# Cache attention of a decode step: eight sequence rounds become three phases, and TensorE's steps are merged anew

## The chip, the core and the metric

The kernel runs as one program on one core of a Trainium2 chip. The metric is the device time of one execution in microseconds (us), the median of several. The core has TensorE (PE in the profile; its weight loads are PEld), VectorE (DVE), ScalarE (ACT), GpSimd (POOL) and SyncE (SP), which here only issues transfers. Every engine works through its own list of instructions in order, and the lists meet at semaphores. Weights and caches lie in HBM, tiles in SBUF (128 partitions), and matmuls write to eight PSUM banks of 128 x 512 floats.

## The reference, cut to what matters

One decoder layer serves a prompt of 256 tokens and 8 sample sequences of one token each. The mixer has 4 recurrent heads (HGRN2) and 8 attention heads (FoX) of width 64. A sample token attends to 2048 past rows, which lie in 16 pages of 128 rows, found through a page table, and to itself:

```
proj = rmsnorm(x) @ w_in                  # [q f i gate | q k v forget]
# sample token of sequence b, head h, past row s
s_past = (q . k_past[s]) / 8 + c_new + suffix[s]     # suffix: sum of later forget logs
s_new  = (q . k_new) / 8
p = softmax([s_past, s_new]);  o = p @ [v_past; v_new]
# prompt: causal attention with forget terms (8 heads), chunkwise recurrence (4 heads)
h += concat(norm(o_hgrn) * gate, norm(o_fox)) @ w_out
h += moe(rmsnorm(h))                      # top 4 of 32 experts
h += sigmoid(h @ w_ple_gate) * (p_emb @ w_ple);  y = rmsnorm(h)
```

All of it is float32. The 128 pages of keys and the 128 pages of values are 32 MB each (256 KB a page). The experts' weights are 12 MB for each of 32 experts, and experts that get more than 64 tokens run again as extra blocks (one such block here, so 33 in all).

## The kernel before

The kernel has a front part (everything up to the router) and the expert loop. All tokens stand as columns: `xT`, `uT` and `proj` hold 264 columns (256 of the prompt, 8 of the samples) by chunks of 128 features. A `ring` of 12 slots (128 x 2048 floats, 1 MB each) takes the weights of the input projection, then cache pages, then expert weights.

The input projection is cut into 7 blocks of 512 features, each into 4 quarters (`block_quarter`, 8 accumulating matmuls). Blocks 0 to 2 (FoX q, k, v) run first and alone; then come the forget logits, the transposes of k and v (`natural`), the suffix sums and their first uses. Everything else of the front part is one list, `STEPS`, which all engines follow in the same order; each engine runs those steps for which it has a function. The list is made of:

- halves of the quarters of blocks 3 to 6;
- the prompt's FoX heads: `fox_a` (scores on PE, row maximum on DVE, exponential on ACT), `fox_b` (normalizing on DVE, transposes on PE), `fox_c` (values on PE);
- the recurrence: `hgd_a`, `hgd_b` for the samples' states, then for each of four heads `hg_l`, `hg_a`, `hg_e`, `hg_b`, `hg_c`, `hg_d`;
- the first half of the output projection (`norm_a`, `norm_b`, `out_mm`, `out_add`);
- the cache attention. A round treats one sequence. Its keys come in 4 chunks of 4 pages (slots 0 to 3), its values in 4 chunks (slots 4 to 7). For each chunk, POOL multiplies the keys by a replica of q (`seq_k` on POOL, one instruction over 128 x 2048), and DVE sums over each head's 64 numbers (`seq_k` on DVE). After the fourth chunk follow maximum, exponential, values and output (`seq_max`, `seq_exp`, `seq_pv`, `seq_out`, `seq_sum`), one stage behind each of the next round's chunks.

The list gives each of the 32 chunk steps two places for other work:

```
for c_ in range(CK):
    if r_ < B:
        STEPS.append(("seq_k", r_, c_))
    for k in range(2):
        STEPS += HALVES.pop(0) if HALVES else []
        if HEADS:
            STEPS += HEADS.pop(0)
        if (c_, k) in TAIL and r_ and not False:
            STEPS.append((TAIL[c_, k], r_ - 1))
```

A key slot is free when DVE has summed its chunk (`k_land_used`); SP waits for that before it issues the chunk that takes the slot next. After the last round come `norm_a(1)`, `norm_b(1)` and the second half of the output projection, then the router and the selection of tokens. In the expert loop PE consumes slot after slot of weights (`up`, `down`), and SP refills each slot when PE has used it (`w_used`).

## Time and profile before

| what | us |
|---|---|
| median of 3 runs | 1592.76 (1585.08 to 1593.83) |
| the profiled execution, its own time | 1597.53 |
| its span in the profile | 1595.7 |
| PE busy, whole span | 1322.0 |
| DVE / ACT / POOL busy | 513.9 / 225.7 / 180.8 |

The page cuts the span into 40 equal slices of 39.9 us. `GB/s` is what the transfers moved in a slice. A window's clock is the mean of what was granted to TensorE, as a share of full speed (2.4 GHz; the lower level is 1.2 GHz). Times within the program are counted from the start of the span. A line such as L712 is a line of the kernel before as printed above.

### The profile page before, as it was taken

What the parts mean: (1) busy time and instruction counts of PE and PEld (TensorE: products, weight loads), DVE (VectorE), ACT (ScalarE), POOL (GpSimd) and SP (SyncE); (2) the same over time, 40 slices, a digit from 0 to 9 for tenths busy, and PEclk for the clock granted to TensorE, in tenths of its full rate; (3) what the DMA queues carried; (4) which work ended last, traced back from release to release, by engine and by line L of the source; (5) the groups of instructions that cost most, each with busy time, mean ns of one, the idle gap of its engine ahead of it and who ended that gap; (6) DMA issues with size and microseconds to landing.
All of it is one profiled execution on the core that took longest, in us unless ns stands there. A gap on an engine that the chain in (4) does not pass through costs nothing.

```text
span 1595.7 us, 18143 instructions
## 1 busy us (share of the span) xinstructions
PE 1322.0 (83%) x6517; PEld 637.4 (40%) x6517; DVE 513.9 (32%) x923; ACT 225.7 (14%) x447; POOL 180.8 (11%) x84
## 2 busy tenths in 40 slices
PE   7967778854578699998898898898898898898787
PEld 5734445532346434432332333333333333333346
DVE  2444456687865522111111111121121021021114
ACT  1211111121201301110110110110110110110111
POOL 4453242334410000000000000000000000000000
PEclk9978777655588789999999999999999999999899
DMA  9524455758476389999999999999999999999940
GB/s 325 177 100 147 163 174 190 230 200 307 133 267 234 134 352 418 414 418 418 416 418 419 416 418 419 416 418 418 417 418 419 417 417 419 417 418 418 417 187 28
DMA packets 130601, 516.64 MB, mean 324 GB/s; under 512 B 13489, under 2 KB 18402, under 8 KB 96674
## 3 DMA queue, kind: packets, MB, share of 16 engines
q1 hardware_dynamic: 121618, 502.74, 79.5%
q10 hardware_dynamic: 8800, 12.85, 2.4%
q8 instruction: 25, 0.41, 0.1%
q0 software_dynamic: 144, 0.52, 0.1%
q14 instruction: 14, 0.11, 0.0%
HBM read 511.54 MB, written 4.53 MB: 323 GB/s over the span
## 4 chain that ended last, share of the span: by engine, by line
PE 37%; DMA 24%; SPq 17%; DVE 15%; issue 4%; ACT 2%; DVEq 0%; ACTq 0%
DMA ring<-in_w_up_dram 23%; SPq L422 9%; SPq L426 7%; PE bank L967 7%; PE bank L998 6%; PE bank L618 6%; PE bank L712 2%; PE bank L1070 2%; PE bank L843 2%; DVE arena L1451 2%; DVE arena L1513 2%; PE bank L942 1%; PE bank L1020 1%; DVE ring L1557 1%; PE bank L585 1%
## 5 line engine op out<-in xcount | busy, mean ns | idle before, releaser
L967 PE MATMUL bank<-ring,proj 128*64 128x512 f32 x2112 | 491.3, 599 | 77.2 <-DMA ring<-in_w_up_dram 75.6
L967 PEld LDWEIGHTS bank<-ring,proj 128*64 128x64 f32 x2112 | 138.3, 136 | 423.6 <-DMA ring<-in_w_up_dram 217.7
L1776 DVE TENSOR_SCALAR arena<-bank 128x512 f32<-128x512 f32 x33 | 22.8, 692 | 775.7 <-PE bank L976 775.7
L998 PE MATMUL bank<-ring,arena 128*64 128x512 f32 x1056 | 239.7, 607 | 6.4 <-ACT arena L1304 6.4
L562 POOL TENSOR_TENSOR ring<-ring,arena 128x2048 f32<-128x2048 f32 x32 | 145.3, 4551 | 233.1 <-DMA ring<-in_cache_k_dram 221.5
L998 PEld LDWEIGHTS bank<-ring,arena 128*64 128x64 f32 x1056 | 74.2, 140 | 150.0 <-issue 141.6
L618 PE MATMUL bank<-uT,ring 128*128 128x264 f32 x448 | 128.0, 444 | 3.0 <-DVE uT L1377 3.0
L618 PEld LDWEIGHTS bank<-uT,ring 128*128 128x128 f32 x448 | 94.8, 219 | 38.5 <-issue 21.4
L1300 ACT ACTIVATE arena<-arena 128x512 f32<-128x512 f32 x33 | 20.8, 630 | 561.7 <-DVE arena L1776 561.7
L1451 DVE TENSOR_REDUCE arena<-ring 128x32 f32<-128x2048 f32 x32 | 72.9, 2278 | 18.6 <-POOL ring L562 18.1
L1020 PE MATMUL bank<-arena 128*128 128x264 f32 (+1 forms) x272 | 67.0, 393 | 2.6 <-ACT arena L1310 2.6
L942 PE MATMUL bank<-arena,proj 128*128 128x128 bf16 x816 | 59.7, 227 | 11.3 <-DVE arena L1755 11.3
L942 PEld LDWEIGHTS bank<-arena,proj 128*128 128x128 bf16 x816 | 54.6, 102 | 18.0 <-issue 10.3
L1786 DVE TENSOR_TENSOR xT<-xT,bank 128x264 f32<-128x264 f32 x136 | 51.7, 425 | 25.7 <-PE bank L1020 25.1
L1020 PEld LDWEIGHTS bank<-arena 128*128 128x128 f32 (+1 forms) x272 | 48.5, 190 | 17.4 <-issue 6.2
L1309 ACT ACTIVATE arena<-bank 64x512 f32<-64x512 f32 x33 | 19.5, 591 | 240.0 <-PE bank L998 240.0
L741 PE MATMUL bank<-ident,arena 128*128 128x128 f32 x24 | 6.8, 417 | 42.9 <-DVE arena L1522 42.9
L712 PE MATMUL bank<-ring,arena 128*32 128x512 f32 x256 | 41.7, 812 | 0.0
L984 PE MATMUL bank<-ident,arena 128*128 128x128 f32 x132 | 21.8, 290 | 18.5 <-DVE arena L1781 18.5
L843 PE MATMUL bank<-proj,ring 128*128 128x264 f32 x128 | 32.6, 405 | 2.6 <-DVE proj L1624 2.6
L944 PE MATMUL bank<-arena,proj 96*128 96x128 bf16 x136 | 31.1, 228 | 0.0
L1070 PE MATMUL bank<-xT,ring 128*128 128x264 f32 x128 | 29.7, 387 | 0.7 <-DVE small L1830 0.7
(338 smaller groups left out, 1113.0 us busy)
## 6 DMA issues: line engine op xcount, KB each, us to landing
ring<-in_w_up_dram SPq DMA_DIRECT2D x264, 1024.0 KB, 20.4
ring<-in_w_down_dram SPq DMA_DIRECT2D x132, 1024.0 KB, 23.7
ring<-in_cache_k_dram SPq DMA_DIRECT2D x128, 256.0 KB, 3.9
ring<-in_cache_v_dram SPq DMA_DIRECT2D x128, 256.0 KB, 4.3
ring<-in_w_in_dram SPq DMA_DIRECT2D x5, 2048.0 KB, 16.1
ring<-in_w_in_dram ACTq DMA_DIRECT2D x2, 2048.0 KB, 10.0
ring<-in_w_out_dram ACTq DMA_DIRECT2D x1, 4096.0 KB, 15.1
ring<-in_w_ple_gate_dram SPq DMA_DIRECT2D x2, 2048.0 KB, 9.8
```

The source lines that it names most:

```text
L422: sp.dma_start(ring[:, s, :], src).then_inc(S(f"w_land{s}"), 16)
L426: sp.dma_start(ring[:, s, :].rearrange("p (c n) -> p c n", c=2), src)\
L562: gp.tensor_tensor(kv, kv, qb[:, b % 2, :].unsqueeze(1).broadcast_to([P, CPG, 512]), ALU.mult)\
L618: last = mm(bank[q % 2][:, 0:NT], w_block(n)[:, c, m * P:(m + 1) * P], uT[:, c, :], start=c == 0, stop=c == KC - 1)
L712: m = mm(bank[4][CH * g:CH * g + CH, :], probs[:, c * CPG + g, :, :].rearrange("p r h -> p (r h)"), ring[:, CK + c, 512 * g:512 * g + 512] ...
L843: last = mm(bank[q % 2][:, 0:NT], w_out_sb[:, 4 * k + c, m_ * P:(m_ + 1) * P], heads(k)[:, c, :], start=c == 0, stop=c == 3)
L942: mm(out, u_parts[:, s, i, k * P:(k + 1) * P], slot_token[:, i, :], start=(i == 0 and s == 0), stop=False)
L967: last = mm(bank[q][64 * hf:64 * hf + 64, :], x_slots[:, k, 64 * u:64 * u + 64], ring[:, k, q * 1024 + hf * 512:q * 1024 + hf * 512 + 512] ...
L998: last = mm(bank[4][at:at + 64, :], hidden_T[:, (kk % 4) * P + (kk // 4) * 64:(kk % 4) * P + (kk // 4) * 64 + 64], ring[:, 8 + kk // 2, (k ...
L1020: last = mm(bank[SCATTER_BANKS[c % 4]][:, 0:NT], y_slots[r, c // 4, (c % 4) * P:(c % 4) * P + P], gates_T[r, c // 4, :], start=True, stop= ...
L1070: last = mm(bank[m_ % 2][:, 0:NT], w_gate[:, c, m_ * P:(m_ + 1) * P], xT[:, c, :], start=c == 0, stop=c == KC - 1)
L1451: last = dve.tensor_reduce(sc[:, 32 * c:32 * c + 32], ring[:, c, :].rearrange("p (a b) -> p a b", b=DH), AX.X, AD)
```

## The change

The cache attention no longer goes sequence by sequence. The keys of all 128 pages come first, through eight slots (6, 7, 0, 1, 2, 3, 4, 5); DVE collects the 1024 scores of each partition in one tile `sc`. One softmax follows for all sequences (`soft_max`, `soft_diag`, `soft_exp`, `soft_sum`, `soft_new`). Then the values come through the same eight slots, and PE sums them over all 16 pages in two PSUM banks, four sequences in each; the new token's own value is added there by a matmul. Two outputs (`v_out`) and one group of sums (`v_sum`) take the place of eight. POOL multiplies the keys page by page, four instructions over 128 x 512 in place of one over 128 x 2048.

The list `STEPS` is made in another way. Block 1 and all that stood ahead of the list are steps now. Each step of TensorE's work has an assumed cost, each step of the cache attention an assumed time; the second is put in where the running sum of the first reaches it. The FoX heads overlap: `fox_c` of a head, `fox_b` of the next and `fox_a` of the one after alternate with the halves. The k and v outputs leave by ACT's queue, and the split of the experts' bias on POOL comes after the keys. The order that results is shown behind the diff.

```diff
-    CK = 4
-    CPG = NPG // CK
+    CPG = 4
+    NCHUNK = NPAGE // CPG
+    PAGE_SLOTS = (6, 7, 0, 1, 2, 3, 4, 5)
+    NS = len(PAGE_SLOTS)
...
-        TAIL = {(0, 0): "seq_max", (1, 0): "seq_exp", (2, 0): "seq_pv", (3, 0): "seq_out", (3, 1): "seq_sum"}
+        for j in range(NCHUNK):
+            PAGES.append((TQ + 3.0 + MUL * (j + 1) + 2.5, "seq_k", j))
...
 # SP
-            pages(cache_k, 0, 0, "k_land", first=True)
-            pages(cache_v, CK, 0, "v_land", first=True)
...
-            with sp.Fori(1, B - 1) as b:
-                pages(cache_k, 0, b + 1, "k_land", (0, 1, 2))
-                pages(cache_v, CK, b, "v_land")
-                pages(cache_k, 0, b + 1, "k_land", (3,))
-            pages(cache_v, CK, B - 1, "v_land")
+            load_w_in(0)
+            load_w_in(1)
+            sp.wait_ge(S("page_in"), 64)
+            pages(cache_k, 0, 0, 0)
+            pages(cache_k, 0, 1, CPG)
+            load_w_in(2)
...
+            for c in range(2, NS):
+                pages(cache_k, 0, c, CPG * c, (S("pt_mm"), 4 * ((PAGE_SLOTS[c]) // 2) + 4))
+            with sp.Fori(1, NCHUNK // NS) as t:
+                for c in range(NS):
+                    pages(cache_k, 0, c, t * (NS * CPG) + c * CPG, (S("k_used"), t * NS + c - NS + 1))
+            for c in range(NS):
+                pages(cache_v, 32, c, CPG * c, (S("k_used"), NCHUNK - NS + c + 1))
+            sp.wait_ge(S("k_used"), NCHUNK)
+            sp.wait_ge(S("z_ok"), 1)
             for j in range(3):
                 load(b_up_rows[E * (j + 1):E * (j + 2), :], b_up[0], "bup_in")
+            with sp.Fori(1, NCHUNK // NS) as t:
+                for c in range(NS):
+                    pages(cache_v, 32, c, t * (NS * CPG) + c * CPG, (S("v_used"), t * NS + c - NS + 1))
...
 # POOL
+            for j in range(NCHUNK):
+                b, c = j // 4, j % NS
+                if j % 4 == 0:
+                    gp.wait_ge(S("qb_ok"), b + 1)
+                if j == LNEW_AT:
+                    new_forget_rows()
+                gp.wait_ge(S(f"page_land{c}"), 16 * CPG * (j // NS + 1))
+                for g_ in range(CPG):
+                    kv = ring[:, PAGE_SLOTS[c], 512 * g_:512 * g_ + 512]
+                    last = gp.tensor_tensor(kv, kv, qb[:, b % 2, :], ALU.mult)
+                last.then_inc(S("k_mul"), 1)
...
 # PE
+            def soft_new():
+                pe.wait_ge(S("qb_ok"), B)
+                for i in range(2):
+                    mm(bank[V_BANKS[i]][:, :], new_T[:, i, :], v_rows[0:B, 2, :], start=True, stop=False,
+                       skip_group_check=True)
+            def seq_v(j):
+                i, g, c = j // NPG, j % NPG, j % NS
+                pe.wait_ge(S(f"page_land{c}"), 16 * CPG * ((NCHUNK + j) // NS + 1))
+                for k in range(CPG):
+                    m = mm(bank[V_BANKS[i]][32 * k:32 * k + FH, :], scores[:, 4 * i + k, g, :],
+                           ring[:, PAGE_SLOTS[c], 512 * k:512 * k + 512], start=False, stop=g == NPG - 1,
+                           tile_position=(0, 32 * k), skip_group_check=True)
+                m.then_inc(S("v_used"), 1)
...
 # DVE
+            def seq_k(j):
+                dve.wait_ge(S("k_mul"), j + 1)
+                dve.tensor_reduce(sc[:, 32 * j:32 * j + 32],
+                                  ring[:, PAGE_SLOTS[j % NS], :].rearrange("p (a b) -> p a b", b=DH), AX.X, AD)\
+                    .then_inc(S("k_used"), 1)
+            def soft_max():
+                dve.wait_ge(S("k_used"), NCHUNK)
...
+                d(STT(sc.rearrange("p (q h) -> p q h", h=FH), sc.rearrange("p (q h) -> p q h", h=FH), -SCALE,
+                      suffix_T.rearrange("p h q -> p q h"), M, AD))
+                d(dve.tensor_reduce(mx, scores.rearrange("p b g h -> p b h g"), AX.X, ALU.max))
+                replicas(mx)
+            def v_out(i):
+                dve.wait_ge(S("v_used"), NPG * (i + 1))
+                if i == 0:
+                    dve.wait_ge(S("pool_stage"), AT["bup_ok"])
+                STT(of[:, i, :], bank[(4, 2)[i]][:, :], rl[:, i:i + 1], ofm, M, M).then_inc(S("of_ok"), 1)
```

PE, the prompt's FoX heads, one head of the kernel before: four instructions of `fox_a` (L731, L733), halves of the input projection (L618), `fox_b` (L741) and `fox_c` (L751 to L753).

```order
L731 MATMUL bank<-proj 128x256
L733 MATMUL bank<-rt,masks 128x256
L618 MATMUL bank<-uT,ring 128x264 x4
L741 MATMUL bank<-ident,arena 128x128 x3
L618 MATMUL bank<-uT,ring 128x264 x4
L751 MATMUL bank<-arena,rows 64x128
```

PE, the same place in the changed kernel: `fox_a` is L829 and L831, a half L690, `fox_c` L849 to L851, a replica of q L762, `fox_b` L839.

```order
L829 MATMUL bank<-proj 128x256
L831 MATMUL bank<-rt,masks 128x256
L690 MATMUL bank<-uT,ring 128x264 x4
L849 MATMUL bank<-arena,rows 64x128
L850 MATMUL bank<-arena,rows 64x128
L851 MATMUL bank<-arena,rows 64x128
L690 MATMUL bank<-uT,ring 128x264 x8
L762 MATMUL bank<-sq,masks 128x512
L839 MATMUL bank<-ident,arena 128x128 x3
```

Between `fox_a` of a head and its `fox_b` there now stand two or three halves and `fox_c` of the head before, where one half stood.

DVE, ahead of the first FoX head, kernel before: the scan that ends the forget logits (L1415), the product for the new score (L1416), q's rows (L1419), copies of k and v (L1427), forget rows (L1435 to L1439), and then the first key chunk (L1451).

```order
L1415 SCALAR_TENSOR_TENSOR rt<-arena,rt 8x256
L1416 TENSOR_TENSOR small<-proj 128x32
L1419 COPY sq<-bank 8x512
L1427 COPY rows<-bank 128x512 x2
...
L1436 COPY c_rows<-bank 128x16
L1438 COPY arena<-small 8x1024
L1439 TENSOR_SCALAR rt<-rt 8x256
L1451 TENSOR_REDUCE arena<-ring 128x32
L1509 TENSOR_SCALAR arena<-bank,c_rows 128x128
```

DVE, the same place in the changed kernel: the scan is L1535, key chunks are L1568, forget rows L1558 to L1562, the product L1540, copies L1550. The two chunks of the second row are chunks 5 and 6.

```order
L1535 SCALAR_TENSOR_TENSOR rt<-arena,rt 8x256
L1568 TENSOR_REDUCE arena<-ring 128x32 x2
L1558 COPY small<-bank 128x8 x2
L1558 COPY small<-bank 8x8
L1559 COPY c_rows<-bank 128x16
L1561 COPY arena<-small 8x1024
L1562 TENSOR_SCALAR rt<-rt 8x256
L1540 TENSOR_TENSOR small<-proj 128x32
L1550 COPY rows<-bank 128x512
L1568 TENSOR_REDUCE arena<-ring 128x32
```

Key chunks 0 to 6 now stand ahead of the forget rows and of the product, and chunks 7 to 10 ahead of the first head.

PE, a head of the recurrence, kernel before: `hg_b` (L794, L798), parts of a round's softmax (L701, L704), `hg_c` (L809), `hg_d` (L818, L823), and a whole round of values (L712, 16 matmuls).

```order
L794 MATMUL bank<-arena 128x128 x2
L798 MATMUL bank<-ident,arena 128x128 x2
L701 MATMUL bank<-small,ones 128x8
L704 MATMUL bank<-rows,masks 128x512
L809 MATMUL bank<-hi_rows,arena 128x128 x8
L818 MATMUL bank<-arena,hi_rows 128x128
L823 MATMUL bank<-arena 128x32 x3
...
L712 MATMUL bank<-ring,arena 32x512 x16
```

PE, the first head of the recurrence in the changed kernel: values are L805 (4 matmuls a chunk), `hg_b` is L891 and L895, `hg_c` L906, `hg_d` L915 and L920.

```order
L796 MATMUL bank<-rows,arena 128x512 x2
L875 MATMUL bank<-proj,ring 128x1 x8
L805 MATMUL bank<-ring,arena 8x512 x12
L891 MATMUL bank<-arena 128x128 x2
L895 MATMUL bank<-ident,arena 128x128 x2
L805 MATMUL bank<-ring,arena 8x512 x4
L906 MATMUL bank<-hi_rows,arena 128x128 x8
L805 MATMUL bank<-ring,arena 8x512 x8
L915 MATMUL bank<-arena,hi_rows 128x128
```

All 32 value chunks now stand inside the four recurrent heads and just behind them, some 8 to a head.

## Rows read from the trace of the kernel before

**Rows 1.** The page, 40 slices: GB/s that the transfers moved.

```profile
GB/s 325 177 100 147 163 174 190 230 200 307 133 267 234 134 352 418 414 418 418 416 418 419 416 418 419 416 418 418 417 418 419 417 417 419 417 418 418 417 187 28
```

**Rows 2.** Windows: length; PE, PEld, DVE, ACT, POOL busy; clock, transfer share, GB/s.

```profile
96.00:256.00 160.00, 112.33 (x423) 71.01 (x422) 89.47 (x136) 24.52 (x67) 65.52 (x15) 0.76 0.47 160
312.00:423.00 111.00, 56.10 (x273) 36.37 (x273) 89.09 (x126) 24.89 (x48) 46.19 (x11) 0.56 0.67 232
580.00:686.00 106.00, 103.55 (x576) 42.92 (x574) 19.73 (x42) 13.93 (x26) 0.00 (x0) 1.00 1.02 417
686.00:1546.00 860.00, 755.32 (x3981) 289.16 (x3978) 138.95 (x296) 99.91 (x187) 0.00 (x0) 0.99 1.00 412
```

**Rows 3.** Chain that ended last, in order of time: start, length, what.

```profile
548.78 13.95 PE bank L967 x64
```

**Rows 4.** Longest waits: SP's queue; then all engines, 96 to 256 us.

```profile
SPq L395 <- DVE arena L1451: 193.6, 23, 16.8
...
PE bank L741 <- DVE arena L1522: 42.9, 7, 14.2
```

**Rows 5.** Groups by line and shape: count, busy us, mean ns, idle before.

```profile
L562 POOL TENSOR_TENSOR ring<-ring,arena 128x2048 f32<-128x2048 f32 x32 | 145.3, 4551 | 233.1 <-DMA ring<-in_cache_k_dram 221.5 <-ACT arena L1147 11.7
L1451 DVE TENSOR_REDUCE arena<-ring 128x32 f32<-128x2048 f32 x32 | 72.9, 2278 | 18.6 <-POOL ring L562 18.1 <-DVE arena L1600 0.2
L484 POOL TENSOR_SCALAR_AFFINE_SELECT expert_rows<-expert_rows 128x32 f32<-128x32 f32 x3 | 0.8, 258 | 0.4
```

**Rows 6.** Timeline, 36 to 92 us: start, length, instructions, idle before.

```profile
55.69 14.51 PE L618 MATMUL bank<-uT,ring 128*128 128x264 f32 x64
...
88.83 1.09 PE L689 MATMUL bank<-sq,masks 8*128 8x512 f32 x2 [0.73 <-issue]
```

**Rows 7.** Timeline, one FoX head of the prompt.

```profile
122.79 0.48 PE L731 MATMUL bank<-proj 64*128 64x128 f32 x2
124.86 2.05 PE L618 MATMUL bank<-uT,ring 128*128 128x264 f32 x8
125.75 2.22 DVE L1513 TENSOR_TENSOR arena<-arena,cmask 128x128 f32<-128x128 f32 x2
131.72 0.90 PE L741 MATMUL bank<-ident,arena 128*128 128x128 f32 x3 [4.81 <-DVE arena L1522]
138.12 0.48 PE L731 MATMUL bank<-proj 64*128 64x128 f32 x2
```

**Rows 8.** Timeline, GpSimd and VectorE together.

```profile
90.63 22.44 POOL L562 TENSOR_TENSOR ring<-ring,arena 128x2048 f32<-128x2048 f32 x5 [11.67 <-ACT arena L1147]
99.64 9.08 DVE L1513 TENSOR_TENSOR arena<-arena,cmask 128x128 f32<-128x128 f32 x2
```

**Rows 9.** Timeline, a sample's state, then one recurrent head.

```profile
273.11 0.69 DVE L1557 TENSOR_TENSOR ring<-ring,arena 128x512 f32<-128x512 f32 x1
402.80 1.28 ACT L1221 ACT_TABLE_LOAD   x1
408.73 4.14 DVE L1471 TENSOR_TENSOR small<-small,snew 128x1 f32<-128x1 f32 x1
415.82 3.00 DVE L1600 SCALAR_TENSOR_TENSOR arena<-arena,bank 128x128 f32<-128x128 f32 x8
```

**Rows 10.** Timeline, pages of values, their matmuls, norms, output projection.

```profile
385.69 9.51 SPq L395 DMA_DIRECT2D ring<-in_cache_v_dram  x16
433.19 6.77 DVE L1618 RECIPROCAL arena<-arena 128x264 f32<-128x264 f32 x4
462.67 2.05 PE L843 MATMUL bank<-proj,ring 128*128 128x264 f32 x8
474.42 6.02 PE L712 MATMUL bank<-ring,arena 128*32 128x512 f32 x32
485.60 3.89 PE L831 MATMUL bank<-arena,pair_ones 128*128 128x264 f32 x8 [0.48 <-ACT hi_rows L1248]
```

**Rows 11.** The page, transfers: KB each, median us from issue to landing.

```profile
ring<-in_cache_k_dram SPq DMA_DIRECT2D x128, 256.0 KB, 3.9
```

More of the change, by code:

```diff
@@ L336, in hybrid_layer_kernel, with work @@
-        assert not HEADS and not HALVES
+        QUARTER, TQ = 3.6, 38.0
+        WORK = []
+        def work(cost, *step):
+            WORK.append((cost, step))
+        work(0.6, "q_nat")
+        for m in range(4):
+            work(QUARTER, "block", 1, m)
+        work(3.7, "ff_mm")
+        work(QUARTER / 2, "block", 2, 0, 0)
+        work(QUARTER / 2, "block", 2, 0, 1)
+        work(0.0, "ff_a")
+        work(QUARTER, "block", 2, 1)
+        work(0.0, "ff_b")
+        work(QUARTER, "block", 2, 2)
@@ new lines, in hybrid_layer_kernel @@
+        FOX = []
+        for t in range(FH + 2):
+            FOX += [[("fox_c", t - 2)] if t >= 2 else [], [("fox_b", t - 1)] if 1 <= t <= FH else [],
+                    [("fox_a", t)] if t < FH else []]
+        COST = {"fox_a": 2.2, "fox_b": 0.9, "fox_c": 1.3}
+        n_half = len(HALVES)
+        for k, piece in enumerate(FOX):
+            while HALVES and len(HALVES) > n_half - round((k + 1) * n_half / len(FOX)):
+                half = HALVES.pop(0)
+                work(*half)
+                if half[1:] == ("block", 4, 3, 1):
+                    work(0.0, "gates")
+                if half[1:] == ("block", 5, 3, 1):
+                    work(3.0, "hi_nat")
+                if half[1:] == ("block", 6, 3, 1):
+                    work(0.0, "out_gate")
+            for st in piece:
+                work(COST[st[0]], *st)
@@ new lines, in hybrid_layer_kernel @@
+        assert not HALVES
+        for p, b in zip("aabababb", (0, 2, 0, 4, 2, 6, 4, 6)):
+            work(2.0 if p == "a" else 3.0, f"hgd_{p}", b)
+        work(0.0, "hg_l", 0)
+        for h in range(HH):
+            for p, cost in zip("aebcd", (2.0, 4.0, 3.0, 5.0, 4.0)):
+                work(cost, f"hg_{p}", h)
+                if p == "c" and h < HH - 1:
+                    work(0.0, "hg_l", h + 1)
+                if p == "d" and h == 1:
+                    work(0.0, "w_out")
+        work(3.0, "norm_a", 0)
@@ L338, in run @@
+        PAGES.sort(key=lambda e: e[0])
+        STEPS, now = [("block", 0, m) for m in range(4)], TQ
+        for cost, step in WORK:
+            while PAGES and PAGES[0][0] <= now:
+                STEPS.append(PAGES.pop(0)[1:])
+            STEPS.append(step)
+            now += cost
+            if step == ("q_nat",):
+                STEPS += [("seq_q", 0), ("seq_q", 1)]
+        STEPS += [e[1:] for e in PAGES]
+        LNEW_AT = 10
         def run(parts):
@@ L722, in seq_sum, with v_sum @@
+            def v_sum():
+                pe.wait_ge(S("of_ok"), 2)
+                for i in range(2):
+                    for c in range(FC):
+                        m = mm(bank[3][:, 264 + 8 * c + 4 * i:268 + 8 * c + 4 * i], of[:, i, c * P:(c + 1) * P],
+                               own_rows[:, 0, 0:4], start=True, stop=True)
                 m.then_inc(S("fo_mm"), 1)
@@ L1634, in _ @@
                  "out_add": out_add})
[L1636 removed]
+            dve.wait_ge(S("fo_ev"), 1)
             norm_a(1)
```

581 lines of the change are left out of this document (292 added, 289 removed).

## The prediction

> **What bounds the kernel now.** I read the slices first [rows 1]. From the 16th slice to the 38th the transfers stand at 414 to 419 GB/s; ahead of that, to about 550 us, they move half as much. The windows say it closer [rows 2]: from 580 to 1546 us the transfers are busy all the time at 412 to 417 GB/s. The expert loop, which begins at 548.78 [rows 3], moves 33 blocks of 12 slots of 1.049 MB, 415 MB; at 417 GB/s that is 996 us, and 549 + 996 is 1545, its end. So the loop is bound by transfers, the change leaves it alone, and its end moves with its beginning. The question is only when the front part ends.
>
> The front part waits on the key slots. SP stood 193.6 us for DVE to free one [rows 4]; POOL worked 145.3 us on the keys but stood 221.5 us for pages [rows 5]. DVE's sum of a chunk costs 2.28 us [rows 5], but it stands in line behind pieces of heads, which wait for TensorE, and TensorE waits for DVE: 42.9 us over seven FoX heads in one line alone [rows 4]. Neither is busy all the time: from 96 to 256 us PE 112 and DVE 89 of 160 us, from 312 to 423 PE 56 and DVE 89 of 111 [rows 2]. The time lies in turns between engines, with four slots too few to bridge them.
>
> **The change, worked through in order of time.** I follow TensorE until its second `norm_a`, which began at 485.60 [rows 10]; the 63 us from there to the expert loop [rows 3] keep their instructions.
>
> *Until the first FoX head.* Block 2 ended at 70.2 [rows 6]. The replicas of q for two sequences now stand ahead of block 1, a third one inside block 2. Each is a matmul of 1.09 us [rows 6]; with the turns to ACT and DVE between I take 5.6 us for the three: block 2 ends near 76. Only then may SP issue chunk 6 into slot 4, which holds block 2's weights. Four pages take 2.4 us to issue (9.51 for 16) [rows 10] and 3.9 to land [rows 11]: 82. The multiply takes 4.55 and the sum 2.28 [rows 5]: 89. Behind that sum, in DVE's line, stand the forget rows and the product, and behind these TensorE's new score, transposes and suffix sums. They need chunk 9 as well, since POOL masks the forget rows after it: 82 plus four multiplies is 100, the mask some 2 more (estimate). The suffix sums are six matmuls of the same width, 1.09 each [rows 6], then come three halves of 2.05 [rows 7] and a replica: 102 + 6.5 + 6.2 + 1.1, less a little that overlaps, is 115. The first head started at 96 before [rows 2], so this piece loses 19 us.
>
> *The FoX heads.* One head lasted 15.33 us (122.79 to 138.12), of which TensorE waited 4.81 for DVE [rows 7]; its own work is 10.5. From 124.86, where the scores were ready, to 131.72 is a chain of 6.86 us on DVE and ACT with one key sum inside. Now TensorE has a half more and another head's `fox_c` to do in that time, 2.05 + 1.2 (estimate): the wait falls to 1.6 and the head to 12.1.
>
> What speaks against this is POOL. Where POOL multiplied without pause, each of two DVE operations with two SBUF inputs took 4.5 us, 9.08 for both [rows 8]: they ended with POOL's instructions, not on their own time. POOL will now be at work nearly all the time, but in pieces a quarter as long: 4.55 / 4 = 1.14 us a page. Nothing shows an instruction of this form; the small one of 0.258 us [rows 5] bounds what a start costs, so a page lies between 1.14 and 1.40. Five of DVE's instructions in a head are of the kinds that waited. If each waits half a page, 2.9 us in place of the 1.6 that are in the chain already, a head takes 13.4; no wait at all gives 10.5, a whole page each 16.2. I take 13.4, since an instruction meets the other at a chance moment.
>
> The Trainium skill has this as a rule: "GPSIMD Engine Reference", section "1. Specifications", says that GpSimd shares its SBUF interfaces with VectorE and collides with VectorE instructions that have two SBUF inputs or run in a 2-port mode. The trace agrees, with 4.5 us a time. By the rule taken at its worst, every one of the five waiting out a whole page, the eight heads would take 23 us more and the kernel would end near 1502 instead of 1478.
>
> There are eight heads and a third of one for the end of the last: 8.3 x 13.4 = 111. The transposes for the recurrence and the gates' four more operations come in between, 7 (estimate). The heads end at 115 + 118 = 233 (before: 256). Key chunks keep pace: 56 us of start and slot waits plus 32 x 4.55 is 202, well ahead of the last sum, which DVE's line puts behind the last head. So POOL's cost is hidden here, up to 5.4 us a chunk.
>
> *States and softmax.* DVE updates eight states with three operations of 0.69 each [rows 9], 16.6. The softmax makes five passes over 1024 numbers, at the sum's pace of 2.28 for 2048 [rows 5] 1.14 each, 5.7, and about a dozen small operations, 4; two key sums 4.6; four turns through TensorE or ACT 4 more (estimates). That is 35: 268. TensorE's matmuls of this stage lie beside it. What is gone are eight rounds of such small steps.
>
> *Recurrence and values.* From the exponentials' table load to the end of `hg_c` a head took 402.80 to 418.82, 16.0 us, with 4.14 lost to POOL's port [rows 9]. That loss goes, as the keys are done. Added are `hg_a`'s five operations ahead (at most 0.69 each as in rows 9, 2.1 taken) and one or two chunks of values between `hg_b` and `hg_c`, 1.5 us each (6.02 for four) [rows 10]: 16.4, four heads 66. POOL's bias split, 16 us long, falls into the first head: 4 more. The values themselves: eight chunks lie ready, 24 follow at 2.4 us of issue each, 58, and w_out's 4 MB on the same engines take 10: 68 plus 4 to land. Both lines end at 338 to 340; I take 340.
>
> *To the second norm.* The first norm's square roots and reciprocals are a chain of 6.77 plus about 5 [rows 10]: 352. Eight steps of 2.05 [rows 10] are 16.4, the turn 1.6: 370.
>
> **Sum.** 485.6 - 370 = 115.6 us less. The profiled execution took 1597.53, which gives 1482; it lay 4.8 above the median of the runs, 1592.76, so the forecast is 1478. By pieces the gain is -19 until the heads, +42 in them, and the rest, 93, in states, recurrence and the tail, where the eight rounds were threaded in.
>
> For the range I vary what is unknown. Downwards: no port waits (24), no in-order wait for chunk 9 (10), heads of the recurrence 2 shorter (8): 1436. Upwards: whole port waits (23), values late by 10, softmax turns 6, first head 7 later: 1524.
>
> **The rivals.**
>
> *TensorE's own work sets the pace* (no engine waits for another). The key pages come early enough and heads take 10.5 as above; the suffix sums start at block 2's end plus small steps. Then 1436 or less. For it speaks that POOL and SP have slack; against it that each line is in order and that DVE's share of a head, two sums and about 3.5 us of its own, is 8 of 10.5 us.
>
> *The clock.* At 56 of 111 us busy the granted clock was 0.56, at 112 of 160 it was 0.76 [rows 2]; at 1.2 GHz a half costs twice 1.81 (14.51 / 8) [rows 6], not 2.05. If the heads fall to that level, three halves cost 4.7 more each head, 39 us, and the projection 12: about 1530. Against it: TensorE would be busy 10.5 of 13.4 us, more than in the window at 0.76.
>
> *Slower: POOL's pages.* If a page costs far more than its share of 4.55, the keys set the end. They end at 56 + 32 c for c us a chunk; up to c = 5.4 this is hidden, from there each us costs 32. The gain of 115 is used up at c = 9.0, 2.25 us a page; at 2.5 us the kernel takes about 1625. The rows bound a page at 1.40, which speaks against it.
>
> *The gain does not reach the end.* If the expert loop could not keep 417 GB/s from its earlier start, or its first weights came late, part of it is given back and the time stays near 1590. Against it: slots 0 to 7 are requested as before, ahead of the router's work.
>
> **How the numbers follow.** My forecast, a gain of 80 to 150, gets 0.70; TensorE's pace 0.12; the clock, or small mishaps of the same size, 0.13; no gain at the end 0.02; the pages 0.03. The range 1436 to 1525 holds most of the first and parts of its neighbours, 8 in 10. Two kernels that differ by under 0.5% (8 us) can't be told apart here. Faster 0.95, same 0.02, slower 0.03.
>
> **What would show it.** In the changed kernel's profile the first `fox_a` should stand near 115 and DVE wait for chunk 6 just ahead of it; heads should follow each other by 13 to 14 us; POOL's pages should take 1.1 to 1.4, their idle time should be for DVE's sums, not for transfers; the last key sum near 235, the first value matmul near 268, the second `norm_a` near 370, the first expert matmul near 433, and the loop should run at 417 GB/s as before. A page over 1.7 us, heads over 17 us, or value matmuls that wait for pages for more than 15 us in sum would make it wrong.

## The result, and the profile after

The changed kernel took 1549.06 us, median of four runs (1552.22, 1554.51, 1545.9, 1528.87); the kernel before, 1590.63 beside it. The ratio is 0.967 (95% interval 0.956 to 0.977). It counts only runs within 1.5% of the fastest of a kernel, so it lies a little under the ratio of the two medians, 0.974. The forecast was 1478 us, range 1436 to 1525: the sign was right, and of the 115 us foretold about 42 came.

Six more runs of the same kernel, taken with the experiments, gave 1557.52, 1530.65, 1552.11, 1553.88, 1554.62 and 1556.17. So there are two groups: two of ten at 1529 to 1531, eight at 1546 to 1558. The first profile (1552.22 us, span 1550.5) belongs to the upper one.

Behind the start of the expert loop nothing is lost. The timeline's rows of its first matmuls (start, length, instructions, idle time before) and the windows (busy time of PE, PEld, DVE, ACT, POOL; granted clock; transfer share; GB/s):

```profile
443.32 2.05 PE L928 MATMUL bank<-arena,pair_ones 128*128 128x264 f32 x8 [0.48 <-ACT hi_rows L1357]
503.94 13.95 PE L1066 MATMUL bank<-ring,proj 128*64 128x512 f32 x64 [0.69 <-ACT proj L1399]
...
540.00:640.00 100.00, 97.56 (x548) 40.93 (x546) 19.73 (x42) 12.74 (x24) 0.00 (x0) 1.00 1.02 417
640.00:1500.00 860.00, 754.57 (x3981) 288.05 (x3978) 138.18 (x294) 99.84 (x187) 0.00 (x0) 0.99 1.01 413
```

The loop begins at 503.94 instead of 548.78 [rows 3], 44.8 us earlier, and the span ends 45.2 us earlier (1550.5 against 1595.7); the transfers keep 413 to 417 GB/s as before [rows 2]. What is missing is missing in front of it: the second `norm_a` stands at 443.3 (485.6 before [rows 10]), where 370 was foretold.

The wait that stands out is this. GpSimd's pages and VectorE's mask line in the timeline, and TensorE behind them:

```profile
107.16 44.05 POOL L623 TENSOR_TENSOR ring<-ring,arena 128x512 f32<-128x512 f32 x36 [0.19 <-POOL arena L550]
122.30 0.47 DVE L1631 TENSOR_SCALAR arena<-bank,c_rows 128x256 f32<-128x256 f32 x1
122.81 28.87 DVE L1634 TENSOR_TENSOR arena<-arena,cmask 128x128 f32<-128x128 f32 x2
151.72 0.29 DVE L1635 TENSOR_REDUCE small<-arena 128x1 f32<-128x128 f32 x1
155.44 0.90 PE L839 MATMUL bank<-ident,arena 128*128 128x128 f32 x3 [29.68 <-DVE arena L1643]
```

VectorE's addition of the causal mask lasted 28.87 us for two; the line's view gives 0.29 us for the shortest and 28.55 for the longest of 16. It ended when GpSimd's run of 36 pages ended, at 151.2. In the kernel before the same line took 9.08 for two beside GpSimd [rows 8].

It is the only such wait in this profile. Here 33 of VectorE's instructions with their operands in SBUF (reductions and small reciprocals not counted) began inside a run of pages; the other 32 were done within 2.3 us, 30 of them while the run went on, in runs of 16 pages too:

```profile
200.80 21.06 POOL L623 TENSOR_TENSOR ring<-ring,arena 128x512 f32<-128x512 f32 x16 [6.34 <-ACT arena L1255]
205.22 4.52 DVE L1649 TENSOR_SCALAR proj<-proj,small 128x264 f32<-128x264 f32 x4 [3.62 <-ACT proj L1295]
213.88 1.85 DVE L1634 TENSOR_TENSOR arena<-arena,cmask 128x128 f32<-128x128 f32 x2
```

Three rows of the groups and of the waits tell the rest:

```profile
L623 POOL TENSOR_TENSOR ring<-ring,arena 128x512 f32<-128x512 f32 x128 | 159.7, 1283 | 66.9 <-ACT arena L1255 41.9 <-DMA ring<-in_cache_k_dram 24.8 <-POOL arena L550 0.2
...
PE bank L839 <- DVE arena L1643: 51.4, 6, 29.7
...
PE bank L805 <- DMA ring<-in_cache_v_dram: 22.6, 10, 5.8
```

A page costs 1.28 us, between the bounds 1.14 and 1.40 (4.55 for four before [rows 5]). TensorE waits 51.4 us for the heads' rows (42.9 before [rows 4]), 29.7 of it once, and its value products wait 22.6 us for pages. Last, the stage from the key sums to the values:

```profile
271.88 1.98 PE L866 MATMUL bank<-hi_rows,masks 8*128 8x512 f32 x4
286.24 2.29 DVE L1568 TENSOR_REDUCE arena<-ring 128x32 f32<-128x2048 f32 x1
293.53 3.78 PE L866 MATMUL bank<-hi_rows,masks 8*128 8x512 f32 x4
309.20 4.40 POOL L628 CAST masks<-arena 32x2048 bf16<-32x2048 f32 x2 [57.30 <-DMA arena<-in_b_up_dram]
314.18 3.92 DVE L1605 TENSOR_TENSOR arena<-arena,small 128x16 f32<-128x16 f32 x1
332.00 4.19 PE L805 MATMUL bank<-ring,arena 128*8 128x512 f32 x24
...
288.00:332.00 44.00, 24.68 (x72) 16.03 (x72) 24.58 (x31) 1.52 (x3) 16.65 (x6) 0.50 0.14 42
332.00:418.00 86.00, 56.81 (x417) 21.80 (x416) 33.71 (x82) 24.08 (x42) 0.00 (x0) 0.80 1.04 377
```

From the end of the last key sum (288.5) to the first value product (332.0) are 43.5 us, in which the transfers stand nearly still, 42 GB/s. From 309.2 on GpSimd's split of the bias (L628) stands beside it, and VectorE's product of 16 columns lasts 3.92 us there (L1605). TensorE's granted clock from 288 to 332 is 0.50, its lower level (1.2 GHz), and the same four matmuls take 3.78 us that took 1.98 before it fell. From the first to the last value product (418.3) are 86 us, in which the transfers are busy throughout, at 377 GB/s.

### The profile page after: what moved, and what is told of

Its sections match the earlier page's. It is cut to its first block, busy times and chain, and to the rows that moved or that the text cites. A ratio compares the mean times of both kernels' runs of the same rounds, so it can differ in the third digit from the quotient of the medians.

```text
span 1550.5 us, 17913 instructions
## 1 busy us (share of the span) xinstructions
PE 1273.3 (82%) x6429; PEld 602.3 (39%) x6429; DVE 473.3 (31%) x814; ACT 217.4 (14%) x426; POOL 196.8 (13%) x183
## 4 chain that ended last, share of the span: by engine, by line
PE 37%; DMA 24%; SPq 21%; DVE 11%; issue 3%; ACT 2%; POOL 1%; DVEq 0%; ACTq 0%; POOLq 0%
DMA ring<-in_w_up_dram 23%; SPq L484 10%; PE bank L1066 7%; PE bank L1097 7%; SPq L488 7%; PE bank L690 6%; PE bank L1041 3%; DVE arena L1634 2%; SPq L452 2%; PE bank L940 2%; PE bank L1169 2%; DVE arena L1568 1%; POOL ring L623 1%; PE bank L657 1%; ACT proj L1399 1%
## 5 line engine op out<-in xcount | busy, mean ns | idle before, releaser
L623 POOL TENSOR_TENSOR ring<-ring,arena 128x512 f32<-128x512 f32 x128 | 159.7, 1283 | 66.9 <-ACT arena L1255 41.9
L690 PE MATMUL bank<-uT,ring 128*128 128x264 f32 x448 | 117.7, 419 | 3.8 <-DVE uT L1487 3.0
L690 PEld LDWEIGHTS bank<-uT,ring 128*128 128x128 f32 x448 | 89.4, 205 | 28.9 <-issue 12.1
L1568 DVE TENSOR_REDUCE arena<-ring 128x32 f32<-128x2048 f32 x32 | 72.6, 2277 | 18.9 <-POOL ring L623 18.6
L1911 DVE TENSOR_TENSOR xT<-xT,bank 128x264 f32<-128x264 f32 x136 | 51.7, 425 | 24.7 <-PE bank L1119 24.1
L805 PE MATMUL bank<-ring,arena 128*8 128x512 f32 x256 | 38.7, 707 | 22.6 <-DMA ring<-in_cache_v_dram 22.6
L1119 PEld LDWEIGHTS bank<-arena 128*128 128x128 f32 (+1 forms) x272 | 48.5, 190 | 17.4 <-issue 6.2
L1419 ACT ACTIVATE arena<-bank 64x512 f32<-64x512 f32 x33 | 19.5, 591 | 239.1 <-PE bank L1097 239.1
L839 PE MATMUL bank<-ident,arena 128*128 128x128 f32 x24 | 5.4, 347 | 51.4 <-DVE arena L1643 51.4
L1634 DVE TENSOR_TENSOR arena<-arena,cmask 128x128 f32<-128x128 f32 x16 | 38.1, 2378 | 0.5
```

What stands on the lines that cost most here:

```text
L623: last = gp.tensor_tensor(kv, kv, qb[:, b % 2, :], ALU.mult)
L690: last = mm(bank[q % 2][:, 0:NT], w_block(n)[:, c, m * P:(m + 1) * P], uT[:, c, :], start=c == 0, stop=c == KC - 1)
L1119: last = mm(bank[SCATTER_BANKS[c % 4]][:, 0:NT], y_slots[r, c // 4, (c % 4) * P:(c % 4) * P + P], gates_T[r, c // 4, :], start=True, stop= ...
L1568: dve.tensor_reduce(sc[:, 32 * j:32 * j + 32], ring[:, PAGE_SLOTS[j % NS], :].rearrange("p (a b) -> p a b", b=DH), AX.X, AD)\
L1634: d(TT(z_, z_, cmask[:, :], AD))
L1911: TT(xT[:, c, :], xT[:, c, :], bank[(5, 6, 7, 2)[c % 4]][:, 0:NT], AD).then_inc(S("y_add"), 1)
```

## The experiments

Two questions were put: what keeps VectorE out for 28 us, and what sets the stages behind the heads. Theory A says that a run of back-to-back GpSimd instructions keeps out a VectorE instruction that needs their common port; B, that the later stages decide the end whatever the heads do.

### The changed kernel again

> The changed kernel as it is, timed again, to see whether one long wait of VectorE is in every execution. Theory A (held out): an addition of VectorE with two SBUF operands (fox_a's causal mask) is kept out for as long as GpSimd multiplies pages back to back; whether that happens is chance, so the times fall in two groups some 20 to 25 us apart (about 1529 and about 1552), and a profile of about 1550 has one instruction of that line above 20 us while one of about 1529 has none above 5 us. Theory B (the later stage decides): the second half, the pages of values with w_out's 4 MB on the queues, sets the loop's start whatever happened in the heads; then the times have one group and a profile without the long wait is no faster than 1545.

Median 1554.25 us, five runs of 1552 to 1558 and one of 1530.65. The profile (1557.52) has the wait again, in the same head, with the same length of run on GpSimd:

```profile
109.24 44.05 POOL L623 TENSOR_TENSOR ring<-ring,arena 128x512 f32<-128x512 f32 x36 [0.19 <-POOL arena L550]
129.35 24.41 DVE L1634 TENSOR_TENSOR arena<-arena,cmask 128x128 f32<-128x128 f32 x2
```

It began 20.1 us into the run, in the first profile 15.7, and ended with the run all the same, at 153.8 against 153.3. So the wait has no length of its own; its end is the run's. That the runs near 1530 are those without it is likely, but no profile caught one.

### Whole chunks on GpSimd

```diff
-                for g_ in range(CPG):
-                    kv = ring[:, PAGE_SLOTS[c], 512 * g_:512 * g_ + 512]
-                    last = gp.tensor_tensor(kv, kv, qb[:, b % 2, :], ALU.mult)
+                kv = ring[:, PAGE_SLOTS[c], :].rearrange("p (g n) -> p g n", n=512)
+                gp.tensor_tensor(kv, kv, qb[:, b % 2, :].unsqueeze(1).broadcast_to([P, CPG, 512]), ALU.mult)
```

> Only edit: GpSimd multiplies a chunk of four pages in one instruction again, with q broadcast over the pages, 32 instructions of about 4.5 us in place of 128 of about 1.25 us. Theory A (held out by a run of short instructions): no instruction of fox_a's mask line lasts over 9.5 us, as before the change; each of the heads pays one or two waits of 2 to 4.5 us, so the heads are not shorter than before the change, about 1530 us (1515 to 1545). Theory B (the later stage decides): 1545 to 1555. Theory C (the length of the multiply is what heads pay, as the prediction had it): slower than the changed kernel, 1560 to 1580, since a head then waits 4.5 us where it waited 1.3.

1557.43 us (1553.6 to 1561.3; ratio to before 0.979, 0.976 to 0.982). The place of the long wait in this kernel's timeline:

```profile
107.93 40.38 POOL L622 TENSOR_TENSOR ring<-ring,arena 128x2048 f32<-128x2048 f32 x9 [0.19 <-POOL arena L550]
132.88 6.60 DVE L1633 TENSOR_TENSOR arena<-arena,cmask 128x128 f32<-128x128 f32 x2
140.16 3.70 DVE L1636 TENSOR_SCALAR small<-small 128x2 f32<-128x2 f32 x1
```

Here VectorE does get in between two of nine back-to-back instructions, after 4.7 us at most, also with a negation of two columns that needs 0.17. All three theories miss with the time: A's 1515 to 1545 is passed by 12, C's "slower than the changed kernel" holds by 3 us against 1554.25, inside the spread. From the first to the last `fox_a` are 131.0 us, in the two profiles of the changed kernel 135.8 and 135.9: chunks cost many waits of 2 to 4.7 us, pages one of 24 to 28, and the sum is nearly the same.

### At most two chunks ahead

```diff
                 gp.wait_ge(S(f"page_land{c}"), 16 * CPG * (j // NS + 1))
+                if j >= 2:
+                    gp.wait_ge(S("k_used"), j - 2 + 1)
```

> Only edit: before it multiplies chunk j, GpSimd also waits until VectorE has summed chunk j-2, so a run of back-to-back pages is at most two chunks, about 10 us. Theory A: the longest instruction of fox_a's mask line is 6 to 11 us instead of 28.5, and the time falls by 10 to 20, to 1529 to 1539, less what GpSimd now loses by waiting for VectorE. Theory B: 1545 to 1555. Theory C: as B, since no multiply gets shorter or longer.

1533.1 us, six runs of 1530.4 to 1536.2 (ratio 0.964, 0.961 to 0.967). The longest instruction of the mask line was 1.25 us, not the 6 to 11 expected, and the upper group is gone. That is A's time, by a better way than A said: GpSimd's run now ended, at 123.2, before the head came. The two heads that follow took 13.2 and 13.3 us (`fox_a` at 125.6, 138.8, 152.1), which is the 13.4 of the forecast. Behind the heads everything is as long as before: 43.5 us from the last key sum (270.9) to the first value product (314.35), 86 to the last one. B falls: what the heads gained arrived at the end.

### The mask on TensorE

```diff
+                    z = a + n - P
+                    mm(bank[6][:, z:z + P], ident[:, :], cmask[:, :], start=False, stop=False, skip_group_check=True)
...
-                for z_ in (logit_p[:, 0:P], logit_p[:, 2 * P:3 * P]):
-                    d(TT(z_, z_, cmask[:, :], AD))
```

> Edit of the changed kernel: fox_a's causal mask is added by TensorE in PSUM (one product of ident with cmask in each of the two row tiles), so VectorE's two additions with two SBUF operands are gone from each head; its other steps stay. Theory A (an addition of two SBUF operands is kept out by a run of short GpSimd instructions): no VectorE instruction from 115 to 280 us lasts over 5 us, the last key sum ends at about 258 to 268 instead of 288, no run is near 1552, and the time is 1525 (1518 to 1533). Theory A2 (any VectorE step without a PSUM operand can be kept out, the small ones too, as the 2-column negation was for 4.2 us in the kernel with whole chunks): the long wait moves to the negation or to the normalising, and some runs stay at 1545 to 1557. Theory B (later stages decide): 1545 to 1552.

1554.49 us (1552.3 to 1557.5). The two-operand additions are gone; the wait is not:

```profile
106.45 44.07 POOL L623 TENSOR_TENSOR ring<-ring,arena 128x512 f32<-128x512 f32 x36 [0.19 <-POOL arena L550]
122.94 0.29 DVE L1635 TENSOR_REDUCE small<-arena 128x1 f32<-128x128 f32 x1
123.59 26.96 DVE L1637 TENSOR_SCALAR small<-small 128x2 f32<-128x2 f32 x1
```

A falls in its first form and A2 holds: the next instruction that needs the port, a negation of two columns, waits 26.96 us, again to the run's end (150.5). Just ahead of it a reduction with one SBUF input ran at its usual 0.29, and those that read PSUM at 0.35 and 0.47. The Trainium skill, page "SBUF — State Buffer", section "Who interferes with whom", sorts them the same way: a reduction never contends, two SBUF inputs or a 2-port mode (copies, `tensor_scalar`) do. It also says that whoever issues first holds the pair "for the whole instruction"; here the wait was for the rest of a run, past the ends of 23 pages, so as a bound on one wait that sentence does not hold in this trace. For the other seven heads it does: their negations took 1.04 us at most.

### A drain every four pages

```diff
+                if j:
+                    gp.wait_ge(S("k_mul"), j)
                 for g_ in range(CPG):
```

> Edit of the changed kernel: before each chunk GpSimd waits for its own last page of the chunk before (its multiply's end), so its run of pages drains every four pages and then goes on; it waits for no other engine. Theory A2 (an instruction of VectorE with both operands in SBUF is kept out while GpSimd runs back to back, whatever that instruction is): a drain lets it in, no VectorE instruction of the heads lasts over 5.5 us, all runs are in one group, 1528 (1520 to 1536). Theory A3 (what let it in with the lag was not the drain but that GpSimd stood for microseconds): the wait of 24 to 29 us stays and most runs are at 1545 to 1558.

1532.85 us, all four runs between 1531.6 and 1535.2 (ratio 0.964, 0.960 to 0.969). GpSimd waits for nothing but its own last page:

```profile
117.25 20.38 POOL L625 TENSOR_TENSOR ring<-ring,arena 128x512 f32<-128x512 f32 x16 [0.17 <-POOL ring L625]
127.21 1.63 DVE L1636 TENSOR_TENSOR arena<-arena,cmask 128x128 f32<-128x128 f32 x2
137.80 20.47 POOL L625 TENSOR_TENSOR ring<-ring,arena 128x512 f32<-128x512 f32 x16 [0.17 <-POOL ring L625]
```

The mask came 10 us into the first row's pages, just as a chunk of four ended, and took 1.63 us for two, the second beside the next chunk. A3, that GpSimd must stand for microseconds, falls: with 0.17 us of drain at each chunk's end no such instruction lasted over 2.3 us. GpSimd had its last page at 232.2, near the 235 that the forecast gave to the last key sum; but that sum ended at 268.9, since VectorE comes to it behind the last head and four state updates.

### At most four chunks ahead

The edit is that of two chunks ahead, with 4 in place of 2.

> Edit of the changed kernel: as the lag of two chunks (1533.1 us), but four: a run of back-to-back pages can be at most about four chunks, 20 us. Theory A2: the longest VectorE instruction of the heads can be 10 to 20 us, between the 1.4 of the lag of two and the 28.5 of the changed kernel, and the time is 1535 (1525 to 1545). Theory A4 (the long wait has another cause than the run's length): as the changed kernel, 24 to 29 us and 1545 to 1557, or as the lag of two.

1538.32 us (1534.8 to 1538.8), within A2's range for the time.

```profile
106.75 24.53 POOL L625 TENSOR_TENSOR ring<-ring,arena 128x512 f32<-128x512 f32 x20 [0.25 <-POOL arena L550]
122.35 9.41 DVE L1636 TENSOR_TENSOR arena<-arena,cmask 128x128 f32<-128x128 f32 x2
```

The run is 24.5 us instead of 44, ends at 131.3, and the two additions with it, at 131.8. With runs of 15, 25 and 44 us the two additions took 0.6 (behind the run), 9.4 and 24 to 29: how long this one wait lasts goes by what is left of the run. A2's 10 to 20 us were missed by little.

### w_out later

The base from here on is the kernel with two chunks ahead (1533.1 us).

```diff
-                if p == "d" and h == 1:
+                if p == "d" and h == 3:
                     work(0.0, "w_out")
```

> Edit of the kernel with the lag of two chunks (1533.1 us): w_out's 4 MB load is issued after the fourth recurrence head instead of the second, so that most value pages have landed before it. Theory D (transfers set the value stage, which took 86.1 us from the first to the last value product in all four profiles so far, whenever it began): the stage falls to 76 to 80 us and the time to 1524 (1520 to 1528). Theory F (the recurrence heads, in order with the value products on TensorE, set it): 84 to 87 us and 1531 to 1535. Theory H (the first output products then wait for w_out): 1533 to 1541.

1542.12 us (1539.4 to 1546.7). The value products now take 76.7 us (311.3 to 388.0) instead of 86, so transfers set that stage, as D said; but the projection pays, as H said, more than it gains (1542 is 1 us above H's range):

```profile
379.93 0.52 ACTq L1319 DMA_DIRECT2D ring<-in_w_out_dram  x1
412.55 6.57 PE L942 MATMUL bank<-proj,ring 128*128 128x264 f32 x16 [22.67 <-DMA ring<-in_w_out_dram]
```

TensorE waits 22.67 us for the 4 MB. They were never hidden: they cost 9.4 us among the values, or 23 behind them.

### State updates behind the softmax

```diff
+        late = [("hgd_a", 4), ("hgd_b", 2), ("hgd_a", 6), ("hgd_b", 4), ("hgd_b", 6)]
+        STEPS = [s for s in STEPS if s not in late]
+        at = STEPS.index(("seq_v", 0)) + 1
+        STEPS[at:at] = late
```

> Edit of the kernel with the lag of two chunks (1533.1 us): of the state updates, those that stood between the softmax's steps (hgd_a 4, hgd_b 2, hgd_a 6, hgd_b 4, hgd_b 6) come behind the first value products in the written order of all engines. It takes 43.5 us from the last key sum's end to the first value product in all four profiles. Theory D (after that transfers set the value stage): the 43.5 become 24 to 30, the value stage stays at 84 to 88, the time is 1517 (1512 to 1523). Theory F (the state updates and the recurrence are one chain with nothing to spare): the value stage grows by what the softmax stage loses, 1530 to 1536.

1524.56 us (1522.3 to 1527.2; ratio 0.961, 0.957 to 0.965), between the theories. From the last key sum to the first value product it is 17.4 us instead of 43.5: the softmax itself needs no more, and 26 us were state updates threaded through it. Of these, 18 come back: the value stage grows to 104.3, because I put the updates between the first and the second value chunk, where no slot comes free:

```profile
285.00:306.00 21.00, 20.20 (x68) 13.05 (x64) 15.08 (x13) 0.20 (x1) 13.86 (x5) 0.50 0.16 51
306.00:389.00 83.00, 56.51 (x412) 22.95 (x408) 33.88 (x82) 23.88 (x41) 0.00 (x0) 0.80 1.04 379
```

For 21 us the transfers move 51 GB/s; then the usual 83 us at 379.

### The bias split early

`b_up` is loaded behind the fourth input block, and its three-way split is moved:

```diff
+                if j == 4:
...
+                    split_bias(32, 32)
+                    split_bias(64, 64)
...
+                if j == 6:
...
+                    split_bias(64, 64)
...
```

> Edit of the kernel with the lag of two chunks (1533.1 us): the three-way split of b_up (about 16.8 us of GpSimd) stands before the multiplies of chunks 4 and 6, where GpSimd waits for pages, instead of beside the softmax; b_up's three loads are issued with w_in's. Theory G (GpSimd's split delays VectorE beside the softmax: 3.92 us for a 16-column product, 2.26 for a 0.69 us update): the 43.5 us from the last key sum to the first value product become 36 to 39 and the time 1528 (1523 to 1533). Theory F (the chain of TensorE's state products at the lower clock sets that stage): 42 to 44 and 1531 to 1537, or slower by the 2 to 7 us that the keys may start later.

1533.41 us (1532.3 to 1538.4), no difference. Both expectations were half right: the 43.5 us became 37.1, as G said, so the split beside the softmax costs 6.4; and the first head came at 133.4 instead of 125.6, 7.8 later. The first waits of GpSimd were no free place.

### Value chunks first, w_out in halves

All of the softmax, then eight value chunks, then state updates and recurrence with one chunk behind each step; `w_out`'s first half is loaded right after the last input block:

```diff
+        STEPS = STEPS[:at] + [("soft_max",), ("soft_diag",), ("soft_exp",), ("soft_sum",), ("soft_new",)]
+        STEPS += [("seq_v", j) for j in range(8)]
+        j, steps = 8, 0
+        for s in rest_:
+            STEPS.append(s)
+            if s[0] != "hg_l" and j < NCHUNK:
+                STEPS.append(("seq_v", j))
...
+        STEPS.insert(STEPS.index(("out_gate",)) + 1, ("w_out", 0))
```

> Edit of the kernel with the lag of two chunks (1533.1 us): all state updates left at the softmax and the recurrence come behind the first eight value chunks in the written order, then one value chunk behind each of their steps; w_out is loaded in two halves, the half that the first projection reads right after the last input block (ring slots 10 and 11), the other after the recurrence. Theory D (transfers set the value stage: 86.1 us with w_out in it, 76.7 without, and 104 with the state updates between its first and second chunk, when only 59 GB/s were moved): from the last key sum to the first value product 17 to 18 us, the value stage 64 to 76 us, the loop starts at 440 to 455 and the time is 1498 (1488 to 1508). Theory F (the states and the recurrence on TensorE and VectorE are the longer chain): the last recurrence head ends 95 or more us after the first value product, 1510 to 1524.

1512.27 us (1507.3 to 1513.8; ratio to before 0.950, 0.946 to 0.954): the best version, 21 us under its base and 37 under the changed kernel's first median. The time is 4 us outside D's range and inside F's, but F's mark, a recurrence that ends 95 us or more behind the first value product, missed: it is 88. The windows of the softmax and of the value stage, and the end of the recurrence in the timeline:

```profile
265.00:283.00 18.00, 6.97 (x16) 3.39 (x16) 10.58 (x18) 1.47 (x3) 2.46 (x2) 0.50 0.36 102
283.00:366.00 83.00, 71.86 (x448) 31.97 (x447) 35.31 (x82) 20.60 (x36) 13.58 (x5) 0.73 1.00 369
...
369.22 0.49 PE L932 MATMUL bank<-arena,hi_rows 128*128 128x128 f32 x2 [2.18 <-DVE arena L1740]
373.18 3.89 PE L945 MATMUL bank<-arena,ones 128*128 128x264 f32 x8 [1.76 <-DVE arena L1751]
```

The values take 82.8 us, not 64 to 76, with the transfers busy throughout; the recurrence ends 5 us behind them, at 371. Both lines are nearly equally long now.

### Key sums and softmax before the last head's end

On that kernel: the self-wait in place of the lag, the last eight key sums and the softmax between the last two heads' steps, all state updates behind.

```diff
+        sums = {("block", 5, 3, 0): (24, 25), ("hi_nat",): (26, 27), ("fox_b", 6): (28, 29), ("block", 6, 1, 0): (30, 31)}
+        soft = {("fox_b", 7): "soft_max", ("block", 6, 2, 0): "soft_diag", ("fox_c", 7): "soft_exp",
+                ("block", 6, 3, 0): "soft_sum", ("out_gate",): "soft_new"}
```

> Edit of the kernel with the value chunks first (1512.3 us), two things: GpSimd waits for its own last page before each chunk in place of the lag of two chunks; and the last eight key sums and the five softmax steps stand in the written order between the steps of the last two heads, ahead of all state updates, instead of behind the first of them. Theory I (with the self-wait GpSimd had its last page at 232, but the last key sum ended at 269, since VectorE came to it only behind the last head, the output gate and two state updates): the last key sum ends at 238 to 248, the first value product is at 252 to 266 instead of 283, and the time is 1492 (1482 to 1500). Theory J (VectorE and TensorE are full up to there, so what moves forward moves the heads back by as much): first value product at 272 or later, 1503 to 1513.

1519.22 us (1515.5 to 1520.1), 7 slower. I's marks were missed by little: the last key sum ended at 248.5, and the first value product came at 268.3, 15 us earlier than in the base. But the time went the other way, further than J said. The last `fox_a` moved from 227.8 to 239.6, the state updates began at 275, and the first `norm_a` stood at 381.2 instead of 373.2: the states and the recurrence were the longer line, and they had been moved back.

### The split ahead of the first page

The loads of `b_up` behind the first two input blocks, the split of the previous sections ahead of the log-forget gather.

> Edit of the kernel with the sums first: b_up's three-way split stands before GpSimd's first page, where it waits from about 24 to 42 us for q's first replica; b_up is loaded behind the first two input blocks. Theory G (the split beside the softmax and the state updates keeps VectorE out: a 0.69 us update took 2.26 and 3.95 there): 4 to 7 us less than the kernel with the sums first, if the heads do not begin over 2 us later. Theory K (the transfers at the start are the bound there, and 0.8 MB more at 400 GB/s, or a late first page, cost 2 to 8 us): no less than it, or up to 4 us more.

1524.13 us (1516.4 to 1527.7), 5 more than its base, as K said, and 1 past its bound. The first head began at 132.0 instead of 120.5.

## Why the prediction was wrong, step by step

The profiled run of the changed kernel is 73 us behind the forecast at the second `norm_a` (443.3 against 370). By its own steps:

- **Until the first head**: 115 foretold, 119.9 measured, 126.4 in the second profile. The chain through chunk 6 and the forget rows was read rightly; 5 us.
- **The FoX heads: the step that failed.** It let each of five instructions wait half a page, "since an instruction meets the other at a chance moment", and took a whole page each as the worst. The page's price was right (1.28 us), and a wait of at most about a page is what 32 of 33 such instructions met in the first profile. As a bound on every one it failed: [rows 8] had shown VectorE let in at the end of an instruction of 4.5 us, and no row stood for a long run of short ones. With 36 pages queued back to back one instruction waited 24.1 and 28.5 us in the two profiles, to the end of the run. From the first to the last `fox_a` are 135.8 us against 100.8 (7 x 13.4 and 7 for gates and transposes): 35 late, 26.5 of it in the first head, which took 39.9 instead of 13.4. In the kernel with two chunks ahead the same stretch takes 107.5: five of its seven heads took 13.2 to 15.6, so the head's price nearly held, and the two with gates or transposes in them 19.7 and 17.8, some 11 us for what was put at 7. In times the wait is worth some 20 us, 1553 (median of the ten runs) against 1533.
- **States and softmax**: from the last `fox_a` to the first value product 76.4 us, against 52.2 by the forecast. The softmax alone is short (17.4 us in two experiments). What was mis-sized is the rest: TensorE's matmuls "lie beside it", it said, but they stand in one written order with the softmax at a granted clock of 0.50, and four of them take 3.78 us in place of 1.98. The bias split, 4 us in the forecast and put into the recurrence, falls here and costs 6.4.
- **Recurrence and values**: 86 us against 72. The two lines were taken as equally long, and both were mis-sized. A recurrent head was put at 16.4; the first three follow each other by 13.1 and 13.5, until value pages are missing. The transfers are the longer line: 2.4 us a chunk is SP's time to issue four pages, which would be 437 GB/s, more than the loop ever gets; measured are 377 in a stage that also writes the states and loads `w_out`. The 22.6 us that value products wait are above the 15 that the prediction named as its own refutation.
- **To the loop**: 25 us from the last value product to the second `norm_a` against 30, 60.6 from there to the loop against 63, and the loop's end moved with its start. These held.

Sum: 5 + 35 + 24 + 14 - 5 = 73. Of the rivals, the clock was named for the heads. It came there only in part: 0.50 from 156 to 164 us, behind TensorE's wait of 29.7 us, where a half took 3.73 us, and 0.84 over the whole of 156 to 264. POOL's pages were named too, by their price; the harm came from their order. The prediction's time for whole page waits, "near 1502", is 1478 + 23 = 1501 by its own numbers.

What stays open is why these instructions did not get in at any of 20 and 24 page ends in the two profiles, where the 32 others in the first one got in within 2.3 us. The traces show one difference. The four that waited to the run's end (the changed kernel twice, the mask on TensorE, four chunks ahead) were each the first of their kind in the run, 15.6 to 20.1 us after its start. All others in the twelve profiles with page-wise multiplies, 387, came within 10 us of the run's start or of the one before them. No run varies this alone, so it is not shown to be the cause; beside whole chunks such a first one got in 25 us after the start. It also stays open whether the two runs near 1530 are those without the wait.

## What to carry to other kernels

Splitting a long GpSimd instruction into short ones made most of VectorE's waits shorter here, and one in a long unbroken run much longer. So give such a run breaks: let GpSimd wait for its own last instruction every few microseconds, which cost 0.17 us a time, and look in the trace for one outlier in a line's durations, not for its mean. When a stage is re-ordered, ask of each transfer hole in it (42 GB/s here, for 43 us) which work in it could stand elsewhere, and price a stage of transfers at the rate that the trace shows under full load, not at the rate of issue. And before moving work forward, find which line ends last: two moves that freed the softmax gained 8 and 21 us, a third that pushed the recurrence back lost 7.

## What the runs showed of the hardware

- A VectorE instruction with its operands in SBUF took 9.1, 24.1, 27.0 and 28.5 us beside a run of back-to-back 128x512 multiplies on GpSimd, each time to the end of that run, in four profiles; it was so with 128x128 operands and with two columns. Reductions and readers of PSUM ran through the same run undisturbed.
- These four are exceptions: 387 other such instructions, in twelve profiles, were done within 2.3 us inside runs of up to 16 pages.
- Runs of 128x2048 multiplies with the same operands let it in after about one instruction, 4.7 us at most.
- With a pause of 0.17 us on GpSimd behind every four pages, by a wait for its own semaphore, no such instruction lasted over 2.3 us, and all four runs were at 1531.6 to 1535.2.
